# Two tails of a decoder step: held key/value loads, early norm weights, a square root, and the last sums on TensorE

## The chip, the cores and the metric

The program runs on one core of a Trainium2 chip. The core has five engines that work side by side and meet at semaphores: TensorE (matmul, PE in the profile, its weight loads PEld), VectorE (DVE), ScalarE (ACT), GpSimd (POOL) and SyncE (SP). Sixteen DMA engines move data; SyncE, ScalarE and GpSimd issue transfers on queues of their own. The metric is the device time of one execution in microseconds (us), a median over runs. Lower is better.

## What is computed

One inference step of a two-layer hybrid decoder for 512 new rows and 8 single-row requests. Layer 0 is an RWKV-7 time mix, layer 1 an attention over keys and values that are projected once from the output of layer 0. After each of them comes a mixture of 16 experts of which each row uses two, and a layer norm. The change lies where an expert layer ends:

```python
def layer_norm(x, g, b):
    xf = x.astype(jnp.float32)
    mu = jnp.mean(xf, axis=-1, keepdims=True)
    var = jnp.mean(jnp.square(xf - mu), axis=-1, keepdims=True)
    return ((xf - mu) * lax.rsqrt(var + LN_EPS) * g + b).astype(x.dtype)

def hier_moe(x, w_gc, b_gc, w_gf, b_gf, w_gate, w_up, w_down):
    ...
    pe, ei = lax.top_k(pf, MOE_TOP_K)
    ...
    for e in range(MOE_EXPERTS):
        h = jax.nn.silu(xt @ w_gate[e]) * (xt @ w_up[e])
        y = y + comb[:, e:e + 1] * (h @ w_down[e])

def trunk(x, shift_init, wkv_init, kv_past, p):
    for layer in range(DEPTH):
        ...
        x = layer_norm(ALPHA * x + h, p['ln_g'][layer, 0], p['ln_b'][layer, 0])
        m = hier_moe(x, p['moe_w_gc'][layer], p['moe_b_gc'][layer], p['moe_w_gf'][layer], p['moe_b_gf'][layer],
                     p['moe_w_gate'][layer], p['moe_w_up'][layer], p['moe_w_down'][layer])
        x = layer_norm(ALPHA * x + m, p['ln_g'][layer, 1], p['ln_b'][layer, 1])
        if layer == DEPTH_A - 1:
            kv_new = jnp.einsum('btd,dgsnh->btgsnh', x, p['b_w_kv'])
```

## The kernel before

All data are fp32. The 520 rows are five tiles: four of 128 rows and one of the 8 requests. Each engine has its own hand-written sequence of instructions; within an engine they run in that order, and between engines semaphores set the order.

`expert_layer` (L1674) is called twice, with `kv` for layer 0 and without for layer 1. It sends the rows to the 16 experts in lists of 96 places, gathers each expert's rows, multiplies by gate, up and down weights (L2161, L2182), copies the results out of the banks on ScalarE (`results`, L2019) and stores them with four transfers an expert into `expert_out` in device memory (L2023). Rows that found no place are treated in a loop of up to 15 spills of 64 rows each, which every engine runs through; in this input layer 0 has no spill and layer 1 has one. After the loop comes the tail:

- GpSimd waits for the stores and gathers, tile by tile, the two expert rows of every row (L2349) into `pair[i]`, which lies in free slots of the weight ring. In layer 0 the tiles come in the order 0, 4 (the requests), 1, 2, 3.
- VectorE adds the two, scaled by the routing weights, to the residual `rows` (`statistics`, L1871), which has been multiplied by ALPHA long before. In layer 0 it also takes mean and variance (L1876, L1878), adds eps (L1880) and applies the gain (L1883). In layer 1 ScalarE takes the sums of the row and of its squares (`moments`, L2058 to L2064), since VectorE is the busier engine there, and VectorE applies gain and shift (`normalise`, L1893 to L1900).
- In layer 0 ScalarE makes the inverse root from a logarithm and an exponential (`roots`, L2070 and L2072). TensorE runs five warming matmuls (`keep_busy`, L1329) when the first pair has landed, turns the normed tile (`turn_rows`, L2251), and ScalarE copies it to `x_early` (L2080). Then TensorE multiplies it by the six chunks of the key/value weights (L2281), one block of 256 columns a chunk, and goes on with the other tiles.

Weights flow through a ring of 14 slots. `Feed.upto` (L273) has SyncE issue the next chunk as soon as its slot's last reader is done. In layer 0 the list of chunks goes on behind the expert weights with the six of `b_w_kv` (1 MB each), so SyncE issues them while the last experts are still at work. The norm weights `gain` and `shift` (rows spread to 128 partitions, in the buffers `xe`) are loaded by ScalarE after the last expert's stores (L2033, L2034).

## Time and profile before

| what | value |
|---|---|
| time, median of 3 runs | 1710.62 us (1710.14 to 1716.27) |
| profiled execution: time, span | 1710.39 us, 1708.6 us |
| TensorE matmul / weight load busy | 1577.1 us (92%) / 1166.7 us (68%) |
| VectorE, ScalarE, GpSimd busy | 603.0 us (35%), 370.9 us (22%), 193.1 us (11%) |
| moved between device memory and core | 330.53 MB, 193 GB/s over the span |

The span is what the profiler saw of one execution; the time has 1.8 us around it. Busy shares are means over very different stages: in the expert layers TensorE and the weight loads are both near their limits, in the tails TensorE stands still. An engine's wait is read in the views of waits and of the timeline: each instruction has its start, its length and, in brackets, how long its engine was idle before it and what ended that.

### The profile page before, as it was taken

Reading aid. Unit: us, or ns where it says so; the run is one execution under the profiler, and the core shown is the slowest. Engines: PE = TensorE matmul, PEld = TensorE weight load, DVE = VectorE, ACT = ScalarE, POOL = GpSimd, SP = SyncE. Lnnn points to the kernel's source line nnn. Section 1 sums busy time; section 2 is a strip of 40 time slices with the busy share of each in tenths; the row PEclk is TensorE's granted clock in tenths of the full one; section 3 lists DMA queues with packets and bytes.
Section 4 is the critical chain, followed back from the end, with each engine's and each line's share of the span. In section 5 each row is a group of like instructions: output and inputs, shape, how many; then the busy total and the mean of one; then the engine's idle time right before and its main releaser. Section 6 shows DMA issues by size and latency. Waiting matters only on the chain. (4 is left out here: it accounts for less than half of the span.)

```text
span 1708.6 us, 46813 instructions
## 1 busy us (share of the span) xinstructions
PE 1577.1 (92%) x20648; PEld 1166.7 (68%) x20648; DVE 603.0 (35%) x1713; ACT 370.9 (22%) x919; POOL 193.1 (11%) x186
## 2 busy tenths in 40 slices
PE   7999999997799999999959999999999989999980
PEld 6878867786568555555548788887878755555550
DVE  5120445665365421212154010004756532121215
ACT  1023234332510111111122000114760011111113
POOL 1000014554400010100020000000000011010002
PEclk8999999999889899999989999999999899999995
DMA  9410001000550899999991086551216389999984
GB/s 292 176 33 25 1 2 37 29 29 28 185 198 37 316 351 378 386 376 376 374 276 65 31 155 136 119 110 60 87 59 228 121 270 380 377 385 376 387 333 156
DMA packets 217976, 330.53 MB, mean 193 GB/s; under 512 B 70409, under 2 KB 117313, under 8 KB 217777
## 3 DMA queue, kind: packets, MB, share of 16 engines
q1 hardware_dynamic: 193648, 285.33, 48.9%
q0 software_dynamic: 7920, 24.78, 5.4%
q10 hardware_dynamic: 16208, 17.44, 2.9%
q8 instruction: 165, 2.70, 0.7%
q14 instruction: 35, 0.28, 0.1%
HBM read 295.14 MB, written 32.39 MB: 192 GB/s over the span
## 5 line engine op out<-in xcount | busy, mean ns | idle before, releaser
L2161 PE MATMUL bank<-ring_extra,xT 128*32 128x256 f32 x3600 | 199.7, 380 | 0.8 <-issue 0.8
L2629 PE MATMUL bank<-x_early,ring 128*128 128x256 f32 (+1 forms) x768 | 171.1, 383 | 3.1 <-PEq L198 1.6
L2161 PEld LDWEIGHTS bank<-ring_extra,xT 128*32 128x32 f32 x3600 | 115.2, 110 | 77.5 <-issue 3.7
L2629 PEld LDWEIGHTS bank<-x_early,ring 128*128 128x128 f32 x768 | 144.9, 190 | 26.1 <-issue 2.7
L2161 PE MATMUL bank<-ring,xT 128*32 128x256 f32 x2544 | 141.5, 380 | 0.8 <-issue 0.8
L1822 DVE TENSOR_TENSOR sg<-sg,bank 128x128 f32<-128x128 f32 x96 | 27.0, 281 | 273.1 <-ACT sg L2011 273.1
L2161 PEld LDWEIGHTS bank<-ring,xT 128*32 128x32 f32 x2544 | 81.6, 110 | 54.9 <-issue 3.0
L2314 POOL DMA_INDIRECT xe<-tokens,lists x30 | 27.8, 927 | 732.9 <-DVE lists L1772 360.9
L386 PE MATMUL bank<-mix,ring 128*128 128x260 f32 x448 | 100.5, 384 | 0.0
L2182 PE MATMUL bank<-ring_extra,hT 128*32 128x256 f32 x1680 | 96.6, 380 | 0.4 <-DMA ring_extra<-in_moe_w_down 0.4
L2011 ACT ACTIVATE sg<-bank 128x128 f32<-128x128 f32 x96 | 26.7, 278 | 320.3 <-PE bank L2161 320.3
L386 PEld LDWEIGHTS bank<-mix,ring 128*128 128x128 f32 x448 | 84.5, 190 | 15.3 <-ACT k L568 2.4
L2281 PE MATMUL bank<-ring_extra,x_early 128*128 128x256 f32 x384 | 84.7, 380 | 0.8 <-ACT x_early L2080 0.8
L2182 PE MATMUL bank<-ring,hT 128*32 128x256 f32 x1392 | 80.5, 380 | 2.9 <-DVE hT L1830 1.8
L2281 PEld LDWEIGHTS bank<-ring_extra,x_early 128*128 128x128 f32 x384 | 72.2, 190 | 11.0 <-issue 1.5
L2182 PEld LDWEIGHTS bank<-ring_extra,hT 128*32 128x32 f32 x1680 | 53.8, 110 | 34.9 <-issue 0.8
L2019 ACT ACTIVATE yo<-bank 128x256 f32<-128x256 f32 x96 | 36.9, 384 | 167.8 <-PE bank L2182 167.8
L1830 DVE COPY hT<-bank 128x384 f32<-128x384 f32 x32 | 17.8, 558 | 140.5 <-PE bank L2145 140.5
L2182 PEld LDWEIGHTS bank<-ring,hT 128*32 128x32 f32 x1392 | 45.2, 110 | 31.0 <-issue 3.8
L1512 PE MATMUL bank<-ring,x_early 128*128 128x256 f32 x256 | 57.6, 382 | 0.0
L1512 PE MATMUL bank<-ring,w 128*128 128x256 f32 x256 | 57.6, 382 | 0.0
L466 PE MATMUL bank<-mix,ring 128*128 128x260 f32 x256 | 57.0, 383 | 0.4 <-issue 0.4
(441 smaller groups left out, 2360.2 us busy)
## 6 DMA issues: line engine op xcount, KB each, us to landing
ring_extra<-in_moe_w_gate SPq DMA_DIRECT2D x75, 512.0 KB, 11.3
ring_extra<-in_moe_w_up SPq DMA_DIRECT2D x75, 512.0 KB, 13.1
ring_extra<-in_moe_w_down SPq DMA_DIRECT2D x37, 1024.0 KB, 15.4
ring<-in_moe_w_down SPq DMA_DIRECT2D x29, 1024.0 KB, 15.4
ring<-in_moe_w_gate SPq DMA_DIRECT2D x57, 512.0 KB, 9.8
ring<-in_moe_w_up SPq DMA_DIRECT2D x57, 512.0 KB, 13.4
ring<-in_a_w_rkv SPq DMA_DIRECT2D x12, 1024.0 KB, 6.7
expert_out<-yo ACTq DMA_DIRECT2D x128, 96.0 KB, 6.6
```

The costliest lines, as they stand in the source:

```text
L386: ins = pe.matmul(pair(job, h)[:, 0:HALF], w[:, kt, q * 128:(q + 1) * 128], mix[n][:, kt, half(h)], start=kt == 0, stop=kt == KT - 1)
L466: ins = pe.matmul(ps[2 * (mt % 2) + h][:, 0:HALF], w[:, kt, (mt % 2) * 128:(mt % 2 + 1) * 128], mix["v"][:, kt, half(h)], start=kt == 0, s ...
L1512: ins = pe.matmul(ps[q][:, 0:256], z[:, kt, t * 128:(t + 1) * 128], w[q][:, kt, :], start=kt == 0, stop=kt == KT - 1)
L1822: dve.tensor_tensor(sg[:, u], sg[:, u], ps[u][:, 0:128], ALU.mult).then_inc(gd, 1)
L1830: dve.tensor_copy(hT[:, :, :], ps[7][:, 0:128 * SUBS].rearrange("p (u k) -> p u k", u=SUBS)).then_inc(hc, SUBS)
L2011: act.activation(sg[:, u], ps[u][:, 0:128], ACT.Sigmoid).then_inc(sd, 1)
L2019: act.activation(yo[e % 2][:, u], ps[3 + i % 2][:, 0:256], ACT.Copy).then_inc(yc, 1)
L2161: ins = pe.matmul(ps[u][32 * q:32 * q + 32, 0:256], xT[:, kt, 32 * u:32 * u + 32], gate_up(w, kt % 2, q), start=kt == 0, stop=kt == KT - 1)
L2182: ins = pe.matmul(ps[3 + i % 2][32 * r:32 * r + 32, 0:256], hT[:, u, 32 * k:32 * k + 32], w[k // 2][:, k % 2, 256 * r:256 * r + 256], star ...
L2281: ins = pe.matmul(ps[kv_banks[f == 2][b]][:, at:at + 256], x[:, kt, f * 128:(f + 1) * 128], w[q][:, kt, :], start=kt == 0, stop=kt == KT - 1)
L2314: pool.indirect_dma_start(out=xe[e % 2][0:CAP, :], out_offset=None, in_=core.tokens, in_offset=bass.IndirectOffsetOnAxis(ap=ids, axis=0)). ...
L2629: ins = pe.matmul(ps[2 * (job % 3) + h][:, 0:n], w[:, kt_, rr, :], z[:, kt_, lo:lo + n], start=kt_ == 0, stop=kt_ == 7)
```

## The change

It has five parts.

1. *Held loads (layer 0).* SyncE issues only three of the six key/value chunks behind the expert weights. The last three are issued after a new wait for the second gather of the first tile (`gat[0][1]`). TensorE takes the chunks one by one as it comes to them in the first tile, no longer all six ahead of it.
2. *Early norm weights.* ScalarE issues the two transfers before the last expert's copies and stores, no longer behind them.
3. *Square root.* In layer 0 one square root with eps as its bias and a reciprocal on VectorE replace VectorE's addition of eps, the logarithm and the exponential. In both layers ScalarE computes a root of eps ahead of the tail, whose result isn't used.
4. *Diagonal products (layer 1).* For tiles 3 and 4 the weighted sum is made by TensorE: an identity product brings the residual into two banks, and products with diagonal matrices, made by VectorE from the routing weights, add the two gathered rows. ScalarE's first pass reads the banks and writes the rows back.
5. *Banks in pairs.* The eight banks of 512 columns are allocated as four pairs, so that ScalarE reads 1024 columns with one instruction.

The diff, cut to its core, engine by engine in the order VectorE, SyncE, ScalarE, TensorE:

```diff
+        self.bank_pairs = [stack.enter_context(nc.psum_tensor(f"banks{i}", [128, 1024], F32)) for i in range(4)]
+        self.banks = [pair[:, 512 * h:512 * h + 512] for pair in self.bank_pairs for h in range(2)]
...
+BY_PE = 3
...
+    combined_in = lambda i: core.bank_pairs[i - BY_PE]
+    spread = lambda i, k: yo[0][:, :, :].rearrange("p u c -> p (u c)")[:, (2 * (i - BY_PE) + k) * 128:(2 * (i - BY_PE) + k) * 128 + 128]
...
-            dve.wait_ge(ag, 2 * i + 1)
-            dve.tensor_scalar(mv[0:n, t, 3:4], mv[0:n, t, 1:2], LN_EPS, None, ALU.add).then_inc(ag, 1)
...
+                if i < BY_PE:
+                    dve.wait_ge(squares, i + 1)
+                else:
+                    dve.wait_ge(totals, i + 1)
+                    dve.wait_ge(squares, i + 1)
+                    centred = pair[i][0:n, 1, :]
+                dve.scalar_tensor_tensor(centred, r, mv[0:n, t, 1:2], gain[0:n, :], ALU.add, ALU.mult).then_inc(scaled, 1)
+            dve.wait_ge(root, i + 1)
+            dve.reciprocal(mv[0:n, t, 2:3], mv[0:n, t, 2:3]).then_inc(ag, 1)
...
+            dve.wait_ge(ys[0], 64 * (EXPERTS // 2))
+            for i in range(BY_PE, TILES):
+                t = order[i]
+                n = tile_rows(t)
+                for k in range(2):
+                    dve.tensor_scalar(spread(i, k)[0:n, 0:n], core.c("ident")[0:n, 0:n], plan["weights"][0:n, k, t:t + 1], None, ALU.mult).then_inc(spread_made, 1)
             statistics(0)
             for i in range(1, TILES):
-                statistics(i)
+                if i < BY_PE:
+                    statistics(i)
                 normalise(i - 1)
...
-        feed.upto(sp, 6 * EXPERTS, next_stop, every)
+        feed.upto(sp, 6 * EXPERTS, next_stop - (3 if kv else 0), every)
...
+        if kv:
+            sp.wait_ge(gat[0][1], 16)
+            feed.upto(sp, 6 * EXPERTS, next_stop, every)
...
+            if e == EXPERTS:
+                act.wait_ge(xt, 2 * EXPERTS)
+                act.dma_start(gain[:, :], io["ln_g"][layer, 1:2, :].to_broadcast([128, D])).then_inc(got, 16)
+                act.dma_start(shift[:, :], io["ln_b"][layer, 1:2, :].to_broadcast([128, D])).then_inc(got, 16)
             if e:
                 results(e - 1)
-        act.wait_ge(xt, 2 * EXPERTS)
-        act.dma_start(gain[:, :], io["ln_g"][layer, 1:2, :].to_broadcast([128, D])).then_inc(got, 16)
-        act.dma_start(shift[:, :], io["ln_b"][layer, 1:2, :].to_broadcast([128, D])).then_inc(got, 16)
...
+                act.wait_ge(combined, i - BY_PE + 1)
+                act.activation(r, combined_in(i)[0:n, :], ACT.Copy, accum_out=mv[0:n, t, 0:1]).then_inc(totals, 1)
...
-            act.activation(mv[0:n, t, 2:3], mv[0:n, t, 3:4], ACT.Ln).then_inc(root, 1)
-            act.wait_ge(root, 2 * i + 1)
-            act.activation(mv[0:n, t, 2:3], mv[0:n, t, 2:3], ACT.Exp, scale=-0.5).then_inc(root, 1)
+            act.activation(mv[0:n, t, 2:3], mv[0:n, t, 1:2], ACT.Sqrt, bias=eps[0:n, :]).then_inc(root, 1)
...
+        def add_residual(i):
...
+            pe.wait_ge(sums, t + 1)
+            for h in range(2):
+                pe.matmul(combined_in(i)[0:n, 512 * h:512 * h + 512], core.c("ident")[0:n, 0:n], rows[0:n, t, 512 * h:512 * h + 512], start=True, stop=False)
+        def add_pair(i):
...
+            pe.wait_ge(spread_made, 2 * (i - BY_PE) + 2)
+            for k in range(2):
+                pe.wait_ge(gat[i][k], 16)
+                for h in range(2):
+                    ins = pe.matmul(combined_in(i)[0:n, 512 * h:512 * h + 512], spread(i, k)[0:n, 0:n], pair[i][0:n, k, 512 * h:512 * h + 512], start=False, stop=k == 1)
+            ins.then_inc(combined, 1)
...
-            w = [as_k(256)(core.take_chunk(pe)) for _ in range(6)]
+            w = []
...
+                    if f == 0:
+                        w.append(as_k(256)(core.take_chunk(pe)))
```

Three places show how instructions move. On SyncE, at the end of layer 0's expert weights, six key/value loads stand in one row before, ahead of the spill loop:

```order
L227 DMA ring<-in_moe_w_down 128x2x1024 x3
L227 DMA ring_extra_5756<-in_moe_w_down 128x2x1024
L227 DMA ring_extra_5757<-in_b_w_kv 128x8x256
L227 DMA ring_extra_5758<-in_b_w_kv 128x8x256
L227 DMA ring_extra_5751<-in_b_w_kv 128x8x256
L227 DMA ring_extra_5752<-in_b_w_kv 128x8x256
L227 DMA ring_extra_5753<-in_b_w_kv 128x8x256
L227 DMA ring_extra_5754<-in_b_w_kv 128x8x256
L1729 TENSOR_LOAD spills
```

After the change the last three stand behind the spill loop, between its end and the first stores of normed rows:

```order
L1972 UNCONDITIONAL_BRANCH
L1971 REGISTER_ALU
L1971 COMPARE_AND_BRANCH
L228 DMA ring_extra_5752<-in_b_w_kv 128x8x256
L228 DMA ring_extra_5753<-in_b_w_kv 128x8x256
L228 DMA ring_extra_5754<-in_b_w_kv 128x8x256
L1994 DMA rows<-rows_home 128x1024
L1994 DMA rows<-rows_home 8x1024
```

The new wait stands ahead of the first of them. On ScalarE, at the end of layer 0's last two experts (`yo` holds an expert's results, `xe` the norm weights), before:

```order
L2011 ACTIVATE sg<-bank 128x128 x3
L2019 ACTIVATE yo_202<-bank 128x256 x3
L2023 DMA expert_out<-yo_202 32x3x256 x4
L2019 ACTIVATE yo_203<-bank 128x256 x3
L2023 DMA expert_out<-yo_203 32x3x256 x4
L2033 DMA xe_196<-in_ln_g 128x1024
L2034 DMA xe_197<-in_ln_b 128x1024
```

and after:

```order
L2031 ACTIVATE sg<-banks 128x128 x3
L2039 ACTIVATE yo_202<-banks 128x256 x3
L2043 DMA expert_out<-yo_202 32x3x256 x4
L2052 DMA xe_196<-in_ln_g 128x1024
L2053 DMA xe_197<-in_ln_b 128x1024
L2039 ACTIVATE yo_203<-banks 128x256 x3
L2043 DMA expert_out<-yo_203 32x3x256 x4
```

The two transfers of norm weights have moved ahead of the last expert's copies and stores. On VectorE, the end of layer 1's tail, from the sums of the fourth tile (tile 3) on, before:

```order
L1871 SCALAR_TENSOR_TENSOR rows_again<-ring,weights,rows_again 128x1024 x2
L1893 SCALAR_TENSOR_TENSOR rows_again<-rows_again,mv,xe_409 128x1024
L1895 RECIPROCAL mv<-mv 128x1
L1900 SCALAR_TENSOR_TENSOR rows_again<-rows_again,mv,xe_410 128x1024
L1871 SCALAR_TENSOR_TENSOR rows_again<-ring_extra_14473,weights,rows_again 8x1024 x2
L1893 SCALAR_TENSOR_TENSOR rows_again<-rows_again,mv,xe_409 128x1024
L1895 RECIPROCAL mv<-mv 128x1
L1900 SCALAR_TENSOR_TENSOR rows_again<-rows_again,mv,xe_410 128x1024
L1893 SCALAR_TENSOR_TENSOR rows_again<-rows_again,mv,xe_409 8x1024
L1895 RECIPROCAL mv<-mv 8x1
L1900 SCALAR_TENSOR_TENSOR rows_again<-rows_again,mv,xe_410 8x1024
```

and after, with TensorE's end of the same tail below it:

```order
L1905 SCALAR_TENSOR_TENSOR rows_again<-rows_again,mv,xe_412 128x1024
L1907 RECIPROCAL mv<-mv 128x1
L1910 SCALAR_TENSOR_TENSOR rows_again<-rows_again,mv,xe_413 128x1024
L1905 SCALAR_TENSOR_TENSOR ring<-rows_again,mv,xe_412 128x1024
L1907 RECIPROCAL mv<-mv 128x1
L1910 SCALAR_TENSOR_TENSOR rows_again<-ring,mv,xe_413 128x1024
L1905 SCALAR_TENSOR_TENSOR ring_extra_14471<-rows_again,mv,xe_412 8x1024
L1907 RECIPROCAL mv<-mv 8x1
L1910 SCALAR_TENSOR_TENSOR rows_again<-ring_extra_14471,mv,xe_413 8x1024
```

```order
L2267 ISA
L2294 MATMUL banks<-rows_again,const 128x512 x2
L2294 MATMUL banks<-rows_again,const 8x512 x2
L2303 MATMUL banks<-ring,yo_418 128x512 x4
L2303 MATMUL banks<-ring_extra_14471,yo_418 8x512 x4
```

The four sums of the last two tiles have left VectorE, and TensorE has twelve matmuls in their place.

## Rows read from the trace of the kernel before

**Rows 1.** Waits of TensorE, 856 to 985 us: line, releaser, total, times, longest.

```profile
PE bank L1329 <- DMA ring_extra<-expert_out,slots: 17.1, 1, 17.1
...
PE bank L2261 <- ACT ring L2084: 0.7, 1, 0.7
```

**Rows 2.** Timeline, end of layer 0's expert layer: start, length, instruction, idle before.

```profile
856.21 1.82 ACTq L2023 DMA_DIRECT2D expert_out<-yo  x4
...
858.60 1.18 ACTq L2034 DMA_DIRECT2D xe<-in_ln_b  x1
864.36 0.96 POOL L2349 DMA_INDIRECT ring_extra<-expert_out,slots  x1 [71.18 <-DMA expert_out<-yo]
865.63 0.95 POOL L2349 DMA_INDIRECT ring_extra<-expert_out,slots  x1 [0.30 <-issue]
...
867.30 1.28 ACT L2070 ACT_TABLE_LOAD   x1 [11.12 <-issue]
...
872.87 7.18 PE L1329 MATMUL bank<-const 128*128 128x512 f32 x10 [17.13 <-DMA ring_extra<-expert_out,slots]
...
877.68 1.28 DVE L1900 SCALAR_TENSOR_TENSOR rows_home<-rows_home,mv,xe 128x1024 f32<-128x1024 f32 x1 [0.59 <-ACT mv L2072]
...
881.76 14.05 PE L2281 MATMUL bank<-ring_extra,x_early 128*128 128x256 f32 x64 [0.83 <-ACT x_early L2080]
```

**Rows 3.** DMA queues in 845 to 856.2 (first), 856.2 to 859.9, 859.9 to 863.1 (last).

```profile
q1 hardware_dynamic: 3009, 3.19, 89.1%
...
DMA packets 1290, 1.30 MB, mean 352 GB/s; under 512 B 18, under 2 KB 1290, under 8 KB 1290
...
q1 hardware_dynamic: 1290, 1.30, 107.9%
...
q10 hardware_dynamic: 501, 0.61, 53.3%
```

**Rows 4.** Chain of waits, end of the program: start, length, what.

```profile
1670.81 1.64 DMA expert_out<-spill_y
...
1673.35 0.96 POOL ring L2349
...
1702.58 1.27 DVE rows_again L1893
1703.97 1.27 DVE rows_again L1900
```

**Rows 5.** Issue to landing: all gathers of L2349, then the six loads of in_b_w_kv.

```profile
DMA to landing us min/median/max: 4.3/5.7/7.2
...
DMA to landing us min/median/max: 18.1/20.1/22.3
```

**Rows 6.** Stretches: bounds, busy time (count) of PE, PEld, DVE, ACT, POOL, clock, DMA.

```profile
876.00:878.00 2.00, 2.00 (x3) 0.68 (x2) 1.41 (x2) 1.61 (x3) 1.60 (x2) 0.50 0.90 322
878.00:880.00 2.00, 2.00 (x6) 0.84 (x5) 2.00 (x2) 0.00 (x0) 0.00 (x0) 0.95 0.93 317
...
1690.00:1692.00 2.00, 0.00 (x0) 0.00 (x0) 1.97 (x3) 1.94 (x4) 0.00 (x0) 0.50 0.07 27
```

**Rows 7.** Timeline of ScalarE, the first exponential of the attention block.

```profile
1167.39 0.72 ACT L2777 ACTIVATE A<-A,m 128x512 f32<-128x512 f32 x1 [1.86 <-DVE m L2694]
```

**Rows 8.** Timeline, end of layer 1's expert layer.

```profile
1674.61 0.96 POOL L2349 DMA_INDIRECT ring<-expert_out,slots  x1 [0.30 <-issue]
...
1677.71 1.28 DVE L1871 SCALAR_TENSOR_TENSOR rows_again<-ring,weights,rows_again 128x1024 f32<-128x1024 f32 x1 [13.06 <-DMA ring<-expert_out,slots]
...
1679.79 1.28 DVE L1871 SCALAR_TENSOR_TENSOR rows_again<-ring,weights,rows_again 128x1024 f32<-128x1024 f32 x1 [0.80 <-DMA ring<-expert_out,slots]
...
1682.20 1.46 POOL L2349 DMA_INDIRECT ring<-expert_out,slots  x1 [0.30 <-issue]
...
1686.62 1.09 POOL L2349 DMA_INDIRECT ring_extra<-expert_out,slots  x1 [0.30 <-issue]
...
1689.57 1.06 ACT L2058 ACTIVATE ring<-rows_again 128x1024 f32<-128x1024 f32 x1 [1.26 <-DVE rows_again L1871]
...
1692.26 0.29 ACT L2064 ACTIVATE mv<-mv,eps 128x1 f32<-128x1 f32 x1
```

36 lines of the change are left out of this document (22 added, 14 removed).

## The prediction

> **What bounds the kernel now.** I read the page first. TensorE is busy for 92% of the span, and its clock stays near full speed except in a few slices, so only a stretch in which TensorE stands still can give time back without less matmul work. The change touches two such stretches, the end of each expert layer. I call them tail A (layer 0, about 856 to 882 us, where the key/value products start) and tail B (layer 1, 1669 us to the end).
>
> In tail A I look at TensorE's waits from 856 to 985 us. Two count: one of 17.1 us for the gather of the first pair, and after the key/value products have begun at 881.76 only one of 0.7 us, at the block's end [rows 1]. The timeline [rows 2] gives the chain behind the first. The last four stores are issued from 856.21 to 858.03. GpSimd, which waited for them, starts the first two gathers at 864.36 and 865.63. At 872.87 the second has landed and TensorE starts five warming matmuls (`keep_busy`; an fp32 matmul shows as two halves, so x10), turns the first tile and from 881.76 works through. So whatever moves the landing of the second gather (872.87) moves the rest of the program one for one.
>
> Why is it late? The transfer view [rows 3] shows the queue of SyncE (q1) moving 1.30 MB between 856.2 and 859.9 us and nothing else moving, although four stores had been issued. Stores and weights share the engines only from 859.9 on. Up to 856.2 that queue had moved 3.19 MB since 845, which is three loads of 128x2048 fp32, 1.05 MB each. So what it carries after 856.2 is the last three key/value loads: just what the change holds.
>
> In tail B the chain of waits [rows 4] runs through spill stores and gather and then almost wholly along VectorE, from 1677.7 to 1705.2. VectorE works on sums and norms nearly without a gap; ScalarE waits for it.
>
> **The change part by part, tail A.** *Stores.* The last was issued before 858.03, and GpSimd started at 864.36. In tail B the last spill store lands 1.64 us after its issue and GpSimd starts 0.90 us after that (1673.35 less 1672.45 [rows 4]). So in tail A the stores landed at about 863.45. Without any other traffic they would land at 858.03 + 1.64 = 859.7, a gain of 3.8: the upper bound. But the change also puts two transfers of norm weights (128x1024 fp32 each, 1.05 MB) ahead of them on ScalarE's queue. At the 352 GB/s of that queue alone [rows 3] that is 3.0 us, and the stores (128x768 fp32, 0.39 MB) add 1.1. Begun at 856.2, where the third load is done, this ends at 860.3; with about half a microsecond to signal, 860.8. Gain 2.7, which I take; lower bound 0, if the norm weights only take the place of the held loads (a loss is out, since they are 1.05 MB in place of 3.15).
>
> *Gathers.* The second gather took 872.87 - 865.63 = 7.2 us beside those loads, against 1679.79 - 1674.61 = 5.2 in tail B [rows 8], where no loads run. Gain 2.0, which I take, being the same operation at the same place in its sequence. Bounds: 0, and 7.2 - 4.3 = 2.9 by the fastest gather [rows 5]. Together tail A gives **4.7 us**, bounds 0 and 6.7.
>
> *Square root.* One activation replaces table load, logarithm, table load, exponential; ten loads of 1.28 us like the one at 867.30 leave ScalarE. VectorE's wait of 0.59 us ahead of its last step (877.68) goes, a reciprocal of one column comes: the first tile is ready at most 0.6 us sooner after its gather. I book 0, because TensorE's warming products end at 880.05 and the tile is ready at 878.96 [rows 2]: they are the cover. How long they take depends on the granted clock, which was 0.50 (its lower level, 1.2 GHz) up to about 878 and near 1.00 (2.4 GHz) after [rows 6]. Half of a 512-wide matmul costs 0.44 us at the upper level (64 halves of 256 columns took 14.05 us [rows 2]), so 0.88 at the lower. All ten low: 8.8 us, 1.6 later than now. All high: 4.4, and then VectorE decides, with TensorE about 1.4 sooner (880.0 against 878.96 less most of 0.6). Both ends go into the range.
>
> *Held loads.* SyncE now waits for the second gather before three loads; behind them stand the row stores and the query weights. Row stores are needed only in the next block, so that costs 0. TensorE takes the chunks one by one: the fourth is needed 10.5 us after the products start (three columns of 3.5), 19.4 us after the gather. The six loads took 18.1 to 22.3 us, with a long queue ahead of them [rows 5]. Now only six gathers of 0.5 MB share the engines: 6.3 MB at 352 GB/s is 17.9 us for everything, and the first of the three lands well before that. I take 0; upper bound 22.3 - 19.4 = 2.9 us of waiting.
>
> *Tables and norm weights.* The next block's first exponential now needs a table load of 1.28 us; ScalarE idles 1.86 us just before it [rows 7], so 0, or 1.28 if that cover is gone. The norm weights are now issued ahead of the last expert's three copies; the slower of the two issues took 1.18 us [rows 2]. TensorE needs the first of those banks again only two parts later, which covers it: 0, or 1.2 without. In tail B the whole spill stage lies between them and the first gather: 0.
>
> **Tail B.** VectorE loses four sums of 1.28 us (5.1 us) and gains four 128x128 products; even at the 1.28 us of a 128x1024 step they fit into its 13.06 us of idleness before 1677.71 [rows 8]: 0. ScalarE's early table load lies in the same wait: 0. TensorE gets eight matmuls (16 halves) on gathered pairs, and four on the residual, at most 7.0 us, which wait for nothing late and fit between the spill's end and 1687. Is TensorE quick enough? Its clock is 0.50 in this stretch [rows 6]. The fourth tile's gathers start at 1682.20, the last one of all at 1686.62 [rows 8]; with the median of 5.7 us [rows 5] they land from 1687.9 on and by 1692.3. All low: fourth tile 1687.9 + 8 x 0.88 = 1694.9, last tile 1701.9. In tail A the level had risen by 878 to 880 with TensorE at products since 872.87, so I take the fourth tile low and the last one high: 1694.9 and 1698.4.
>
> ScalarE is free at 1692.55, after the third tile's moments. From the start of a tile's copy its squares are ready 2.7 us later and its root 3.0 us later (1689.57 to 1692.26 and 1692.55 [rows 8]). So the last tile's copy starts at 1698.4, its squares are ready at 1701.1, and VectorE needs 2.66 more (1702.58 to 1705.24 [rows 4]): end at 1703.8, a gain of **1.5 us**. All high: TensorE is done before ScalarE, squares at 1692.55 + 3.0 + 2.7 = 1698.25, end 1700.9, gain 4.3. All low: squares 1704.6, end 1707.3, a loss of 2.0.
>
> **Sum.** 4.7 + 1.5 = 6.2 us. The profiled execution took 1710.39 us (its span 1708.6), 0.2 below the median of 1710.62. Forecast **1704.2 us**.
>
> **A rule against the rows.** [Rows 3] show no byte of ScalarE's queue (q10) between 856.2 and 859.9, then 53.3% of the engines' time for it. The Trainium skill (DMA: Bandwidth & Descriptors, section Queues, rings and completion order) says that each engine takes turns between the queues' rings and takes one ring's descriptors in order. By the turns alone the stores would have moved from 856.2 on, at half of 352 GB/s for 2.2 us, and holding the loads would give about 1 us there in place of 2.7, the sum 4.5 and the time 1705.9; the rows bear the turns out only after 3.7 us. The order in a ring speaks against this change: it is the first rival below.
>
> **Rivals.** *1. The norm weights take the place of the held loads.* They now stand ahead of the last stores in the same queue, 3.0 us of traffic against the 3.7 us that the stores stood still. Against it: that time now starts 5 us earlier. Then only the gathers gain: 2.0 + 1.5 = 3.5 us, 1706.9. Chance 0.17.
>
> *2. The diagonal products run at the low clock throughout.* Tail B then loses 2.0 us: 4.7 - 2.0 = 2.7, 1707.7. For it: 0.50 throughout that stretch, and products with waits between them; against it: the rise in tail A. Chance 0.06. The Trainium skill (TensorE: Matmul & The Clock Gate, section HAM oscillation) says that short bursts between waits for transfers start at the low level each time; by that this rival would be the likeliest, with 1707.7 us.
>
> *3. All goes well.* High level for the products and a short warming: 4.7 + 1.4 + 4.3 = 10.4, 1700.0. Chance 0.12.
>
> *4. Slower: the held loads come late.* Place: TensorE at the fourth chunk in tail A. Each microsecond by which it lands more than 19.4 us after the second gather costs one, and the change as a whole is slower from 19.4 + 6.2 = 25.6 us on. For it: 22.3 us was seen; against it: that is still short of 25.6, and with a far longer queue. At 30 us: 1710.4 + 4.4 = 1714.8. Chance 0.05.
>
> *5. The holding does not take place* (SyncE passes its wait early): tail B alone, 1708.9. The gather's semaphore cannot be full before its data are there. Chance 0.02.
>
> The forecast has the remaining 0.58.
>
> **How the numbers follow.** Forecast with its bounds and rivals 1 to 3 give 1700.0 to 1707.7; left out are rivals 4 and 5 and the tails of the others, about 0.15. Faster or slower by over 0.5% means 8.6 us, about what a measurement of this kernel can tell from no change. Faster by that: rival 3 and a tenth of the forecast, 0.19. Slower: a part of rival 4, 0.03. Within: 0.78.
>
> **What would show it.** Right in tail A: nothing on SyncE's queue after about 857 us, GpSimd's first gather at about 861.7, the second landed 6.5 us later, TensorE's products from about 877, no wait for key/value loads. Right in tail B: ScalarE's copies out of the banks at about 1694.9 and 1698.4, less what tail A gave, VectorE idle ahead of both. Wrong: a first gather after 863; a TensorE wait for `in_b_w_kv`; a last copy that waits for TensorE beyond 1701.

## The result, and the profile after

The changed kernel takes **1708.74 us** (median of 12 runs, 1705.9 to 1713.4). The kernel before, measured again beside it, takes 1712.49 (12 runs, 1708.44 to 1716.27). The ratio is 0.9978 with a 95% interval of 0.9968 to 0.9988: 3.8 us faster (2.1 to 5.5). The forecast was 1704.2 us, 6.2 below the execution it was made against, with a range up to 1707.7; the measured time lies above it.

The profiled execution of the changed kernel took 1713.4 us (span 1711.6), longer than the one of before that the forecast used, though the kernel is faster. So the two spans can't be subtracted. I compare **stages** instead. *Stage A* runs from the end of ScalarE's last copy of an expert's output in layer 0 to the first key/value product, *the middle* from there to the end of the last spill copy of layer 1, *stage B* from the first gather of layer 1 to the end of VectorE's last instruction.

Stage A in the timeline of the changed kernel (start, length, instruction, idle before), the counterpart of [rows 2]:

```profile
855.90 2.00 ACTq L2043 DMA_DIRECT2D expert_out<-yo  x4
861.91 0.97 POOL L2397 DMA_INDIRECT ring_extra<-expert_out,slots  x1 [68.36 <-DMA expert_out<-yo]
863.18 0.96 POOL L2397 DMA_INDIRECT ring_extra<-expert_out,slots  x1 [0.30 <-issue]
...
869.11 7.59 PE L1330 MATMUL banks<-const 128*128 128x512 f32 x10 [13.68 <-DMA ring_extra<-expert_out,slots]
...
873.18 1.28 DVE L1910 SCALAR_TENSOR_TENSOR rows_home<-rows_home,mv,xe 128x1024 f32<-128x1024 f32 x1
...
876.53 1.04 PE L2275 MATMUL banks<-const,rows_home 128*128 128x128 f32 x8
```

The first gather starts 6.0 us after the first of the last stores (8.15 in [rows 2]); the second gather's landing, which starts the warming products, is 5.93 us after its own issue (7.24). The first tile is ready at 873.18 + 1.28 = 874.46, but the warming products end only at 876.70. From 878.31 the products run. TensorE's waits from 856 to 985 us, the counterpart of [rows 1], show that nothing waits for a held load:

```profile
PE banks L1330 <- DMA ring_extra<-expert_out,slots: 13.7, 1, 13.7
...
PE banks L2329 <- ACT x_early L2103: 0.7, 1, 0.7
PE banks L2285 <- ACT ring L2107: 0.7, 1, 0.7
```

The transfers in the same stretch, by windows (bounds, length, busy time of PE, PEld, DVE, ACT, POOL, granted clock, DMA share, GB/s):

```profile
845.00:855.90 10.90, 9.51 (x167) 6.30 (x159) 0.57 (x2) 2.30 (x6) 0.00 (x0) 1.00 1.00 339
855.90:859.00 3.10, 0.00 (x0) 0.00 (x0) 0.00 (x0) 0.00 (x0) 0.00 (x0) 0.87 0.83 276
859.00:862.00 3.00, 0.00 (x0) 0.00 (x0) 0.00 (x0) 0.00 (x0) 0.09 (x1) 0.50 0.11 35
862.00:869.00 7.00, 0.00 (x0) 0.00 (x0) 1.45 (x2) 1.49 (x2) 5.48 (x6) 0.50 0.53 160
869.00:880.00 11.00, 10.15 (x26) 5.39 (x27) 10.55 (x15) 1.67 (x4) 5.07 (x5) 0.72 1.03 365
```

and the queues in the second of these windows, the counterpart of [rows 3]:

```profile
q10 hardware_dynamic: 489, 0.78, 75.5%
q1 hardware_dynamic: 62, 0.06, 5.6%
```

ScalarE's queue (q10) now moves at once (0.78 MB, at most 0.39 of it the stores and the rest mainly norm weights), and from 859 to 862 the engines are nearly idle. Yet the gather waits until 861.91, for the last of the four stores: it takes 3.7 us from its issue to its landing, where the median of the four is 2.5.

Stage B in the timeline, the counterpart of [rows 8]:

```profile
1683.55 5.75 PE L2294 MATMUL banks<-rows_again,const 128*128 128x512 f32 x8 [11.04 <-DVE rows_again L1879]
...
1692.04 6.57 PE L2303 MATMUL banks<-ring,yo 128*128 128x512 f32 x8 [2.74 <-DMA ring<-expert_out,slots]
...
1698.54 4.30 PE L2303 MATMUL banks<-ring_extra,yo 8*8 8x512 f32 x8
1698.64 1.02 ACT L2083 ACTIVATE rows_again<-banks 128x1024 f32<-128x1024 f32 x1 [1.22 <-PE banks L2303]
...
1702.88 1.01 ACT L2083 ACTIVATE rows_again<-banks 8x1024 f32<-8x1024 f32 x1 [1.28 <-PE banks L2303]
...
1705.59 1.27 DVE L1905 SCALAR_TENSOR_TENSOR ring_extra<-rows_again,mv,xe 8x1024 f32<-8x1024 f32 x1 [1.54 <-ACT ring_extra L2087]
...
1706.97 1.27 DVE L1910 SCALAR_TENSOR_TENSOR rows_again<-ring_extra,mv,xe 8x1024 f32<-8x1024 f32 x1
```

VectorE no longer carries the end, as it did in [rows 4]. ScalarE waits for TensorE twice (1.22, 1.28 us), VectorE then for ScalarE. The clock in this stage, by windows with the columns above, the counterpart of [rows 6]:

```profile
1688.00:1690.00 2.00, 1.29 (x4) 0.09 (x1) 2.00 (x2) 1.33 (x4) 1.71 (x1) 1.00 0.95 387
1690.00:1692.00 2.00, 0.00 (x0) 0.00 (x0) 1.96 (x4) 1.90 (x6) 0.88 (x1) 0.76 0.94 373
1692.00:1694.00 2.00, 1.96 (x3) 0.96 (x4) 1.90 (x2) 0.25 (x1) 0.00 (x0) 0.50 0.75 295
...
1698.00:1700.00 2.00, 2.00 (x6) 0.35 (x5) 1.77 (x3) 1.32 (x3) 0.00 (x0) 1.00 0.57 231
```

The residual products raised the clock to its upper level by 1688. It fell while TensorE waited 2.74 us for the fourth tile's gather, so that tile's eight halves took 6.57 us at the lower level, and the last tile's began at the upper one.

### The profile page after: what moved, and what is told of

It reads as the page before. It is cut to its first block and busy times, and to the rows that moved or that the text cites. A ratio compares the mean times of both kernels' runs of the same rounds, so it can differ in the third digit from the quotient of the medians.

```text
span 1711.6 us, 46849 instructions
## 1 busy us (share of the span) xinstructions
PE 1599.7 (93%) x20672; PEld 1173.7 (69%) x20672; DVE 598.0 (35%) x1713; ACT 359.9 (21%) x908; POOL 192.5 (11%) x186
## 5 line engine op out<-in xcount | busy, mean ns | idle before, releaser
L2185 PE MATMUL banks<-ring_extra,xT 128*32 128x256 f32 x3600 | 199.7, 380 | 0.8 <-issue 0.8
L2677 PE MATMUL banks<-x_early,ring 128*128 128x256 f32 (+1 forms) x768 | 171.1, 383 | 3.5 <-DMA ring<-in_b_w_q 1.8
L2185 PEld LDWEIGHTS banks<-ring_extra,xT 128*32 128x32 f32 x3600 | 115.2, 110 | 77.5 <-issue 3.7
L2677 PEld LDWEIGHTS banks<-x_early,ring 128*128 128x128 f32 x768 | 144.9, 190 | 26.4 <-issue 2.7
L2185 PE MATMUL banks<-ring,xT 128*32 128x256 f32 x2544 | 141.5, 380 | 0.8 <-issue 0.8
L2185 PEld LDWEIGHTS banks<-ring,xT 128*32 128x32 f32 x2544 | 81.5, 110 | 55.0 <-issue 3.0
L387 PE MATMUL banks<-mix,ring 128*128 128x260 f32 x448 | 100.5, 384 | 0.0
L2206 PE MATMUL banks<-ring_extra,hT 128*32 128x256 f32 x1680 | 98.3, 385 | 0.4 <-issue 0.4
L387 PEld LDWEIGHTS banks<-mix,ring 128*128 128x128 f32 x448 | 84.5, 190 | 15.3 <-ACT k L569 2.4
L2329 PE MATMUL banks<-ring_extra,x_early 128*128 128x256 f32 x384 | 84.8, 380 | 0.7 <-ACT x_early L2103 0.7
L467 PE MATMUL banks<-mix,ring 128*128 128x260 f32 x256 | 57.0, 383 | 0.4 <-issue 0.4
## 6 DMA issues: line engine op xcount, KB each, us to landing
ring<-in_moe_w_down SPq DMA_DIRECT2D x29, 1024.0 KB, 14.6
```

The costliest lines, as they stand in the source:

```text
L387: ins = pe.matmul(pair(job, h)[:, 0:HALF], w[:, kt, q * 128:(q + 1) * 128], mix[n][:, kt, half(h)], start=kt == 0, stop=kt == KT - 1)
L467: ins = pe.matmul(ps[2 * (mt % 2) + h][:, 0:HALF], w[:, kt, (mt % 2) * 128:(mt % 2 + 1) * 128], mix["v"][:, kt, half(h)], start=kt == 0, s ...
L2185: ins = pe.matmul(ps[u][32 * q:32 * q + 32, 0:256], xT[:, kt, 32 * u:32 * u + 32], gate_up(w, kt % 2, q), start=kt == 0, stop=kt == KT - 1)
L2206: ins = pe.matmul(ps[3 + i % 2][32 * r:32 * r + 32, 0:256], hT[:, u, 32 * k:32 * k + 32], w[k // 2][:, k % 2, 256 * r:256 * r + 256], star ...
L2329: ins = pe.matmul(ps[kv_banks[f == 2][b]][:, at:at + 256], x[:, kt, f * 128:(f + 1) * 128], w[q][:, kt, :], start=kt == 0, stop=kt == KT - 1)
L2677: ins = pe.matmul(ps[2 * (job % 3) + h][:, 0:n], w[:, kt_, rr, :], z[:, kt_, lo:lo + n], start=kt_ == 0, stop=kt_ == 7)
```

## The experiments

Each was profiled once and, but for the third trace of before, timed beside the kernel before. Ratios are against that one, whose medians were 1712.49 beside the changed kernel and 1711.99 to 1713.32 beside the others. Stage A is split at the first gather and at the start of the warming products.

| kernel | median us, ratio (95%) | traced us | A: to gather, to warming, to product | A | middle | B |
|---|---|---|---|---|---|---|
| before | 1712.49 | 1710.39 | 8.18, 8.51, 8.89 | 25.58 | 787.36 | 31.89 |
| before again | 1715.63, 1.0010 (0.9997 to 1.0023) | 1717.19 | 9.42, 8.16, 8.56 | 26.14 | 792.21 | 31.99 |
| before, third | one run | 1715.07 | 9.31, 7.71, 8.21 | 25.23 | 791.46 | 32.04 |
| changed | 1708.74, 0.9978 (0.9968 to 0.9988) | 1713.40 | 6.05, 7.20, 9.20 | 22.45 | 794.64 | 30.81 |
| changed again | 1709.45, 0.9978 (0.9963 to 0.9993) | 1709.21 | 6.14, 7.31, 8.14 | 21.59 | 788.58 | 29.52 |
| norm weights late | 1707.48, 0.9970 (0.9957 to 0.9983) | 1708.23 | 5.76, 7.02, 7.76 | 20.54 | 789.87 | 31.28 |
| nothing held | 1711.09, 0.9987 (0.9971 to 1.0004) | 1710.27 | 9.07, 7.53, 8.58 | 25.18 | 787.41 | 30.85 |
| sums on VectorE | 1709.91, 0.9990 (0.9975 to 1.0005) | 1709.47 | 5.65, 7.11, 8.12 | 20.88 | 789.87 | 31.85 |
| logarithm, exponential | 1706.89, 0.9976 (0.9960 to 0.9993) | 1708.96 | 5.61, 7.46, 8.75 | 21.82 | 789.48 | 31.09 |
| warming A early | 1709.82, 0.9991 (0.9975 to 1.0008) | 1707.40 | 7.20, 6.13, 8.30 | 21.63 | 789.35 | 30.69 |
| warming B | 1708.14, 0.9976 (0.9962 to 0.9990) | 1708.28 | 5.80, 7.03, 9.15 | 21.98 | 791.27 | 28.11 |
| six held | 1712.35, 1.0005 (0.9991 to 1.0019) | 1712.41 | 5.94, 7.04, 11.50 | 24.48 | 792.38 | 31.43 |
| norm late, warming B | 1708.86, 0.9968 (0.9953 to 0.9983) | 1714.50 | 5.88, 7.80, 8.95 | 22.63 | 790.34 | 31.52 |
| the same, warming A early | 1709.43, 0.9973 (0.9958 to 0.9988) | 1716.42 | 6.15, 6.80, 8.18 | 21.13 | 791.21 | 32.96 |

**The changed kernel again** (no edit).

> The changed kernel once more, unaltered. Stage A runs from the end of ScalarE's last copy of an expert's output in layer 0 (855.86 in the changed kernel's trace) to the first key/value product (878.31): 22.45 us, and 25.58 before. Stage B runs from the first gather of layer 1 (1677.43) to the end of VectorE's last instruction (1708.24): 30.81 us, and 31.89 before. Theory: the change is worth these two differences, 3.1 and 1.1 us, and the 7.3 us that the middle of the program was longer in the changed kernel's trace are dips of the granted clock that fall elsewhere in every execution. Then stage A comes out at 22.0 to 23.0, stage B at 30.3 to 31.3, and the middle (first key/value product to the end of the last spill copy, 794.64) is shorter by 2 us or more or longer, with its dips at other places. Rival: the change itself makes the middle slower (its loads and stores come at other times), then the dips lie again at 1199 to 1206 and 1400 to 1404 and the middle is 793.5 to 795.5.

Stage A came out at 21.59 and stage B at 29.52, both below what I had expected to see repeat, so a single trace gives a stage of this kernel to about 1 us only. In stage B the clock rose at another moment than in the first trace: the residual products took 7.26 us in place of 5.75, the fourth tile's then 5.29 in place of 6.57 and the last one's 3.60 in place of 4.30. The middle was 6.1 us shorter than in the first trace of the same instructions. One of the dips, in windows of the first trace and then of this one (columns as above):

```profile
1198.00:1202.00 4.00, 4.00 (x44) 3.33 (x42) 2.50 (x13) 1.95 (x5) 0.00 (x0) 0.69 1.05 386
1202.00:1206.00 4.00, 4.00 (x49) 3.79 (x46) 1.95 (x12) 1.36 (x5) 0.00 (x0) 0.50 0.16 56
1206.00:1210.00 4.00, 4.00 (x59) 3.21 (x59) 2.25 (x12) 2.39 (x7) 0.00 (x0) 0.95 0.00 0
```

```profile
1198.00:1202.00 4.00, 4.00 (x76) 3.35 (x74) 2.12 (x11) 2.25 (x6) 0.00 (x0) 1.00 1.07 365
1202.00:1206.00 4.00, 4.00 (x67) 3.66 (x68) 3.40 (x23) 3.00 (x9) 0.00 (x0) 1.00 0.90 328
1206.00:1210.00 4.00, 4.00 (x61) 3.35 (x61) 2.57 (x13) 2.67 (x8) 0.00 (x0) 1.00 0.02 9
```

TensorE is busy throughout in both, but at 0.50 to 0.95 of the clock in one and at 1.00 in the other. The rival falls: the dip at 1199 isn't a consequence of the change. It came back in only one other trace, that of *warming B*.

**Before, twice more** (no edit).

> The kernel before once more, unaltered, for a second trace of it. The forecast was made against one execution of 1710.39 us with a mean granted clock of 0.966; 35 executions since have a median of 1712 to 1712.7 us and a mean clock of 0.964. Theory: stage A (25.58 us in the first trace) and stage B (31.89 from its first gather) repeat within 0.7 us, and what the first trace had less than the usual execution is in the middle (787.36 us), where it had few dips of the granted clock: the middle comes out at 788 to 793 where this execution is one of 1711 us or more. Rival: the stages themselves vary, and the gain of 3.1 to 4.7 us in stage A or 1.2 in stage B is partly the choice of trace: stage A under 24.5 or stage B under 31.2.

> The kernel before a third time, one look only, with the same expectations as for the second trace of it: stage A 24.9 to 26.3 us, stage B 31.2 to 32.6, and the middle at 787 to 793 with its clock dips at places of its own. The rival (the stages vary as much as the gain) wants stage A under 24.5 or stage B under 31.2.

Stages A and B repeat (25.23 to 26.14, 31.89 to 32.04). The middle is 792.21 and 791.46, 4 to 5 us more than in the trace that the forecast was made against. The windows over the middle of the three traces of before, in the table's order, show the same 8898 matmuls with more busy time at a lower mean clock:

```profile
881.76:1669.12 787.36, 767.46 (x8898) 573.50 (x8898) 238.83 (x859) 159.29 (x425) 30.72 (x35) 0.99 0.63 203
```

```profile
883.63:1675.84 792.21, 771.84 (x8898) 574.61 (x8898) 239.23 (x860) 159.19 (x425) 30.82 (x35) 0.98 0.63 202
```

```profile
882.19:1673.65 791.46, 773.39 (x8898) 576.04 (x8898) 239.73 (x860) 159.19 (x425) 30.82 (x35) 0.98 0.63 202
```

So the first trace of before was a favourable one (1710.39 us, 2.1 below the median of 1712.49), while the two later ones, with 1717.19 and 1715.07, lie above theirs of 1713.32. The middle is 790.3 us in the mean of these three and 790.4 in the mean of the eleven traces of the changed kernel and its variants: there is no sign that the change lengthens it. The ratio of before to itself, 1.0010 with an interval of 0.9997 to 1.0023, is a measure of what the timing can tell.

**Nothing held.**

```diff
-        feed.upto(sp, 6 * EXPERTS, next_stop - (3 if kv else 0), every)
+        feed.upto(sp, 6 * EXPERTS, next_stop, every)
...
-        if kv:
-            sp.wait_ge(gat[0][1], 16)
-            feed.upto(sp, 6 * EXPERTS, next_stop, every)
```

> The changed kernel with all six key/value loads issued early again, as before (products still take them one by one); the rest as changed. Theory: the three loads that are held are what cost the stores and gathers their time, so the first gather comes again about 8.2 us after the first of the last stores (6.0 with them held), the second gather takes its 7.2 us again, and stage A is 25 to 26.5. If the norm weights, now ahead of the stores too, add to it, 26 to 27.5. Rival (the gain in stage A came from something else, the norm weights or the square root): stage A stays at 22 to 23.5.

The first gather went back to 9.07 us after the last copy (in the timeline, the stores are issued from 856.38, the gather starts at 865.41) and stage A to 25.18, just below the 25.23 to 26.14 of the three traces of before. The second gather did not go back as far: 6.25 us from its issue to the warming, where I had expected 7.2. With early norm weights and the square root still in, stage A gains 0.5 us over the mean of before (25.65); the other 3.5 us, down to the mean of 21.73 in the four traces with the changed code for this stage, come with the holding. Every trace with just the last three loads held has a stage A of 20.5 to 22.6 us, the four without holding 25.2 to 26.1. In time (1711.09) this version can't be told from the changed kernel.

**Norm weights late.**

```diff
-            if e == EXPERTS:
-                act.wait_ge(xt, 2 * EXPERTS)
-                act.dma_start(gain[:, :], io["ln_g"][layer, 1:2, :].to_broadcast([128, D])).then_inc(got, 16)
-                act.dma_start(shift[:, :], io["ln_b"][layer, 1:2, :].to_broadcast([128, D])).then_inc(got, 16)
             if e:
                 results(e - 1)
+        act.wait_ge(xt, 2 * EXPERTS)
+        act.dma_start(gain[:, :], io["ln_g"][layer, 1:2, :].to_broadcast([128, D])).then_inc(got, 16)
+        act.dma_start(shift[:, :], io["ln_b"][layer, 1:2, :].to_broadcast([128, D])).then_inc(got, 16)
```

> The changed kernel with the two norm-weight loads back behind the last four stores on ScalarE's queue, as before; the rest as changed. Theory: at 851.5 they are early enough to be mostly moved when the last stores come (855.9), so the first gather stays 6.0 us (5.7 to 6.3) after the first of the last stores, and the loads now lie beside the gathers instead: second gather and stage A the same or up to 1 us later, stage A 22.4 to 23.5. Rival (the second case of the forecast's rivals, the norm weights take the place of the held loads ahead of the stores): the first gather comes 1.0 us or more sooner after the stores (5.0 us or less) and stage A is 21.4 or less.

The first gather stands at 5.76, within the 5.65 to 6.14 of the four traces with the changed code for this stage, which have early norm weights; the rival wanted 5.0 or less. Early norm weights hold the stores up by some 0.2 us (5.91, the mean with the unaltered code, less 5.76), if at all. The rival's other sign, a stage A of 21.4 or less, did come (20.54), but mostly by quick warming products (6.14 us in place of 6.5 to 7.6). In time this version can't be told from the changed kernel.

**Six held.**

```diff
-        feed.upto(sp, 6 * EXPERTS, next_stop - (3 if kv else 0), every)
+        feed.upto(sp, 6 * EXPERTS, next_stop - (6 if kv else 0), every)
```

> The changed kernel with all six key/value loads held until the second gather has landed, in place of the last three. It asks what is left of the transfers' price in the stores and gathers. Theory: with three loads held the stores' path is nearly as free as it gets, so the first gather comes 5.5 to 6.0 us after the last stores (5.65 to 6.14 now), the second gather still takes 7.0 us or more from there on nearly idle queues, and the first products now wait for the loads: first key/value product at 23.5 to 26 us after the last copy (landing of the first held load 9.5 to 11 us after its issue). Rival (the early loads still in front hold the stores): the first gather at 4.5 us or sooner.

As the theory had it: the gather at 5.94, the warming at 7.04 after it, as with three held. Holding three loads more frees neither of them further, and only the price of late loads is added. That price shows in the time as well: 1712.35 us, a ratio of 1.0005, so the gain of the change is gone. A window ahead of the first gather (columns as above), the gather in the timeline, and TensorE's waits from 856 to 985 us:

```profile
857.60:860.40 2.80, 0.00 (x0) 0.00 (x0) 0.00 (x0) 0.00 (x0) 0.00 (x0) 0.50 0.02 2
```

```profile
860.40 0.97 POOL L2397 DMA_INDIRECT ring_extra<-expert_out,slots  x1 [68.26 <-DMA expert_out<-yo]
```

```profile
PE banks L1330 <- DMA ring_extra<-expert_out,slots: 13.4, 1, 13.4
PE banks L2329 <- DMA ring_extra<-in_b_w_kv: 4.9, 2, 4.7
```

For 2.8 us almost nothing moves (a DMA share of 0.02), and the gather waits all the same: the last store takes 3.8 us from issue to landing, where the median of the four is 2.2. So it isn't other traffic that keeps this store from landing sooner; what does, no run shows.

**Logarithm and exponential.** Layer 0's addition of eps, logarithm and exponential are restored; the square root, the reciprocal and, in this layer, the early root of eps go.

> The changed kernel with layer 0's square root taken back to logarithm, exponential and the addition ahead of them, the rest as changed. Stage A (end of the last copy of an expert's output to the first key/value product) was 22.45, 21.59 and 20.88 us in three traces with the changed code for it, 25.58 before. Theory: the ten warming products end after the first tile is ready (0.9 to 2.1 us after in these traces), so the longer chain on ScalarE is mostly hidden: stage A 21 to 23.5; VectorE's first tile is ready about 3 us later (22.5 us after the last copy in place of 18.3 to 19.1), and if that passes the end of the warming products, stage A shows up to 2.5 us of it. Rival (the square root is a part of the gain of its own): stage A is 24 or more.

Stage A is 21.82, in the middle of what the square root gives. The timeline shows the longer chain and what it costs:

```profile
872.57 1.28 ACT L2099 ACT_TABLE_LOAD   x1 [15.60 <-DVE mv L1890]
874.09 1.28 ACT L2101 ACT_TABLE_LOAD   x1
875.62 1.28 DVE L1914 SCALAR_TENSOR_TENSOR rows_home<-rows_home,mv,xe 128x1024 f32<-128x1024 f32 x1 [1.94 <-ACT mv L2101]
876.96 1.09 PE L2282 MATMUL banks<-const,rows_home 128*128 128x128 f32 x8 [0.52 <-DVE rows_home L1914]
```

The tile is ready at 19.93 us after the last copy, 0.9 to 1.8 later than with the square root (I had said about 3), and the turn waits 0.52 us for it. Beside warming products of 6.4 us that is the price; beside one of 7.6 it would be nothing. Booking the square root at 0 was right to half a microsecond.

**Sums on VectorE.**

```diff
-BY_PE = 3
+BY_PE = TILES
```

> The changed kernel with the last two tiles of layer 1 summed on VectorE again (all five tiles' sums there, as before), the rest as changed. Theory: stage B, from its first gather to the last VectorE instruction, goes back from 30.81 to 31.5 to 32.3 us, stage A stays at 22.0 to 23.0; in time 1.1 us more than the changed kernel. Rival (the products on TensorE at the low clock gain nothing that VectorE would not): stage B stays within 0.3 us of 30.8.

Stage B is 31.85, beside 31.89 to 32.04 in the three traces of before. The diagonal products are its whole gain; the banks stay in pairs here, and that alone gives nothing in this stage. Stage A, untouched, came out at 20.88, one more sign of its spread.

**Warming A early.**

```diff
-            pe.wait_ge(gat[0][1], 16)
+            pe.wait_ge(gat[0][0], 16)
             keep_busy(core, pe, ps[0], 5)
```

> The changed kernel with the ten warming products of layer 0 started at the landing of the first gather in place of the second. Theory: these products, not the first tile, end last in stage A now, so starting them 2.7 us sooner lets the tile decide: turn at 18.5 to 19.2 us after the last copy (19.1 to 20.7 now) and first key/value product at 20.2 to 21.0 (20.88 to 22.45 now), as the tile was ready at 18.3 to 19.1. The held key/value loads land in time still. Rival (the held loads or the clock end last then): VectorE's tile is ready at the same time, but TensorE waits for a landing of the key/value weights, or the clock has fallen again by the turn, and the first products are no sooner than 21.6.

The tile decides, as the theory said: it is ready at 19.74 and the turn starts at 19.80. But stage A is 21.63, not 20.2 to 21.0. First, the first gather came at 7.20 in this trace: the last store took 4.8 us from issue to landing in place of 3.7, for a cause that I didn't find. Second, TensorE wasn't there for the early start:

```profile
869.16 2.04 PE L1330 MATMUL banks<-const 128*128 128x512 f32 x2 [13.77 <-issue]
```

VectorE took up the first gather at 867.41; the products started 1.75 us later, after idle time that no landing ended. Ahead of this instruction stand only the empty passes of the spill loop; that they hold it is likely, but the trace names nothing. The part after the first gather is shorter, 14.43 us against 15.2 to 16.4 with the unaltered code, but that is no time that can be measured.

**Warming B.**

```diff
                 add_residual(i)
+            keep_busy(core, pe, ps[4], 4)
             for i in range(BY_PE, TILES):
                 add_pair(i)
```

> The changed kernel with eight warming products put between the residual products and the pair products of layer 1's fourth tile, into a bank that nothing uses by then. Theory: the fourth tile's pair products run at the lower clock because TensorE stands idle for 2 to 3 us ahead of them; with no idle time they stay at the upper level (8 in 3.4 to 4.0 us in place of 5.3 to 6.6), ScalarE's copy of the fourth tile waits no longer for TensorE, and stage B (first gather to the last VectorE instruction; 30.81, 29.52, 31.28 and 30.85 in four traces) is 28.2 to 29.2. Rival (the last landings or ScalarE's own chain decide): the products are faster, but stage B stays at 29.5 or more. Third: the warming products themselves run at the lower clock and hold the pairs back: stage B 31.5 or more.

Stage B is 28.11, the theory's value. TensorE's timeline in stage B:

```profile
1681.13 5.69 PE L2294 MATMUL banks<-rows_again,const 128*128 128x512 f32 x8 [11.05 <-DVE rows_again L1879]
1686.75 3.70 PE L1330 MATMUL banks<-const 128*128 128x512 f32 x8
1690.51 3.67 PE L2303 MATMUL banks<-ring,yo 128*128 128x512 f32 x8
1694.12 3.60 PE L2303 MATMUL banks<-ring_extra,yo 8*8 8x512 f32 x8
```

With the idle time filled, the granted clock is 1.00 from 1686 to 1698, and the fourth tile's halves take 3.67 us in place of 6.57. That confirms that the fall of the clock in that gap is what slows them. In time (1708.14 us) it can't be told from the changed kernel.

**Two combinations**, for a version that beats both kernels.

> The changed kernel with two of the edits that were tried together: norm weights back behind the last stores (stage A 20.54 us with that) and eight warming products ahead of layer 1's pair products (stage B 28.11 with that). Theory: both stages keep their lengths, 20.3 to 22.0 and 27.9 to 28.8 us, which is 7 to 9 us less than before in the two together; the time is 1704 to 1706.5 against 1712 before (ratio 0.9953 to 0.9968), and clearly under the changed kernel's 1708.7 to 1709.5. Rival (some of what the stages gain is given back in the middle, by more time at the lower clock): the stages are as short, but the time is 1707 or more.

> The same with the warming products of layer 0 started at the landing of the first gather as well. Theory: in the trace with that edit alone TensorE came out of the empty passes of the spill loop only 1.75 us after that landing, and then the tile decided (turn 0.06 us after the tile was ready), so the edit is worth what the warming products lasted past the tile, 0.4 to 2.1 us: first key/value product 14.4 to 15.0 us after the first gather (14.43 with it, 14.78 to 16.40 without), stage B 27.9 to 28.8, time 1703.5 to 1706. Rival: nothing more than with the two other edits, time within 0.5 us of theirs, as the executions spread by 3 us.

Both missed. Times of 1708.86 and 1709.43 can't be told from the changed kernel's, and in the traces stage B was 31.52 and 32.96. TensorE's timeline in the first of the two:

```profile
1684.02 7.26 PE L2293 MATMUL banks<-rows_again,const 128*128 128x512 f32 x8 [11.16 <-DVE rows_again L1879]
1691.21 5.77 PE L1330 MATMUL banks<-const 128*128 128x512 f32 x8
1696.82 3.60 PE L2302 MATMUL banks<-ring,yo 128*128 128x512 f32 x8
```

and a window over it (columns as above), with the residual products of *changed again* below:

```profile
1684.02:1694.00 9.98, 9.98 (x12) 2.75 (x13) 8.88 (x9) 7.10 (x14) 6.62 (x6) 0.50 0.89 321
```

```profile
1680.75 7.26 PE L2294 MATMUL banks<-rows_again,const 128*128 128x512 f32 x8 [11.16 <-DVE rows_again L1879]
```

Here the clock rose only during the warming products: the residual took 7.26 us, they took 5.77, and the pairs started at 19.0 us after the first gather in place of 14.6. This is the third case of the expectation for *warming B*. Late norm weights, which both combinations share, aren't what delays the rise: *changed again* has early ones and the same slow residual products, while with *norm weights late* alone these took 5.68 us. TensorE's instructions of stage B, the same in *warming B* and the two combinations, go with a stage of 28.1, 31.5 or 33.0 us, depending on when the clock rises, and these runs show nothing in the program that sets it. No version here is shown to beat the changed kernel.

## Why the forecast was too low

Two steps failed: the gathers' term was twice its size, and the sum was subtracted from one favourable execution. The means of the stages: A over the four traces with the changed code for it (both of *changed*, *sums on VectorE*, *warming B*) and the three of before, B over the six traces with the changed code and norm weights and the three of before.

| term | forecast | measured |
|---|---|---|
| stores, to the first gather | 2.7 | 8.97 - 5.91 = 3.1 |
| gathers, to the start of the warming | 2.0 | 8.13 - 7.16 = 1.0 |
| square root, warming, to the product | 0 | 8.55 - 8.65 = -0.1 |
| diagonal products | 1.5 | 31.97 - 30.73 = 1.2 |

*Stores.* The queue's part held: ScalarE's queue moved as soon as hardly anything of SyncE's stood ahead. The size came close (2.7 against 3.1) by luck, as its two parts were wrong in opposite ways. I had 3.0 us of norm weights ahead of the stores; with them behind, the gather came only some 0.2 us sooner, so rival 1 fell too. And I had a store land 1.64 us after its issue without other traffic, from tail B; here the last one takes 3.5 to 3.9 us in the four traces with the norm weights ahead, 3.6 with them behind and 3.8 with all loads held. That landing, and not the traffic ahead, sets the gather now. This also judges the rule of the Trainium skill that was weighed there (DMA: Bandwidth & Descriptors, section Queues, rings and completion order): by turns between the rings, holding would have been worth about 1 us. *Nothing held* and the four traces with held loads differ by 9.07 - 5.91 = 3.2, so here the rows decide against a sum made by turns alone.

*Gathers: this term was mis-sized.* I took 5.2 us from tail B as "the same operation at the same place in its sequence". From the second gather's issue to the warming it is 5.8 to 6.1 in the four traces, 5.9 in the mean, and 5.8 with all six loads held, so the 0.7 above 5.2 isn't the held loads' doing; what it is stays open. And the 7.2 that I took for before was the longest of three: 7.24, 6.89, 6.44, in the mean 6.9. The term is 1.0, half of what I wrote, and by the one trace with nothing held the holding alone gives 7.53 - 7.16 = 0.4 of it.

*Square root, held loads, tables.* Booked at 0, and 0 within the spread. The cover that I named, the warming products, is what ends last: in the first trace it outlasts the tile by 2.2 us. No wait for `in_b_w_kv` appears in any trace with three held, so rival 4 didn't come; rival 5 neither, since stage A moves with the holding. The next block's table load stayed covered: ScalarE ends it at 1163.73 in the first trace and idles another 0.56 us, for VectorE, before that exponential.

*Diagonal products.* The mechanism was right for the first trace: fourth tile at the lower level, last one mostly at the upper, ScalarE's copies waiting for TensorE. The gain is 1.2 from the first gather; that gather itself comes 0.2 us later after the spill copy than before (4.18 to 4.56 against 4.22 to 4.23), so 1.0 is left. The timeline shows where: ScalarE issues the four spill stores within 2.10 us in place of 1.84, the first line of before and the second of the changed kernel:

```profile
1669.30 1.84 ACTq L2051 DMA_DIRECT2D expert_out<-spill_y  x4
```

```profile
1673.14 2.10 ACTq L2072 DMA_DIRECT2D expert_out<-spill_y  x4
```

Only in *logarithm, exponential*, with 1.80 us, does the gather come as early as before (4.18); why stays open.

ScalarE copied the last two tiles 21.2 and 25.5 us after the first gather in the first trace, where the forecast has 21.6 and 25.1 (1694.9 and 1698.4 less 1673.35). Rival 2 wanted the low level throughout; it holds for the fourth tile in the row at 1692, but not for the last tile, whose row at 1698 has 1.00. The rule of the Trainium skill named beside it (TensorE: Matmul & The Clock Gate, section HAM oscillation: bursts between waits for transfers start low) agrees with the fourth tile, which starts at 0.50 after a wait of 2.74 us; the last tile's products follow without a wait. Rival 3's clock came about in *warming B*.

**The largest single error is in the last step, the sum.** It subtracts the terms from an execution of 1710.39 us, "0.2 below the median of 1710.62". Twelve runs have a median of 1712.49, and the first trace's middle was 4 to 5 us shorter than in the two later ones. Of the 4.5 us between forecast and result, 2.1 are this anchor (1712.49 - 1710.39). Another 1.3 are the terms: 6.2 forecast, 3.9 + 1.0 = 4.9 found in the stages. The last 1.1, between 4.9 in the stages and 3.8 in time, lies inside the interval of 2.1 to 5.5, and I can't say more of it. My range made room for the terms, and none for the spread of the execution that they were subtracted from: counted from 1712.49, its upper end would be 1709.8, above the result.

## What to carry to other kernels

Where single executions of a kernel spread by more than the change is worth, forecast the difference and price it by stages whose ends are set by named instructions; before you trust the total of one trace, look whether its untouched part is as long in others. A load that isn't needed yet, issued just ahead of a store that someone waits for, delays that store (here by 3.2 us for three loads of 1 MB), and holding it until the waiter is served cost nothing here as long as it still landed before its use; with six held it did not, and the gain was lost. When a fixed block of warming work hides a chain, shortening the chain gives nothing until the block is moved too.

## What the runs showed of the hardware that was not expected

- The granted clock falls to 0.50 while TensorE is busy without a gap (1202 to 1206 in the first trace of the changed kernel), in some executions of the same instructions and not in others. In the first combination it stays at 0.50 from 1684.02 to 1694 under products without a gap, while in *warming B*, where TensorE's products of this stage begin at 1681.13, it is 1.00 from 1686 on. The middle lasted 787 to 792 us in three traces of before and 789 to 795 in two of the changed kernel.
- The last of the four stores lands late even when hardly anything else moves: 3.7 us after its issue in the first trace of the changed kernel (median of the four 2.5), 3.8 with all six loads held (median 2.2, DMA share 0.02 in the 2.8 us before the gather). The last of the four spill stores of layer 1 takes 1.64 us.
- The second gather of 0.5 MB takes 5.7 us from its issue to VectorE's sum (863.18 to 868.84) though the engines are at half load (160 GB/s from 862 to 869).
- With the first gather landed, TensorE's first warming product still comes 1.75 us (*warming A early*) and 2.5 us (the second combination) after VectorE has taken that gather up, and no landing ends its idle time. The empty passes of the spill loop are the likely cause, not a shown one.
